# Delta rule: level masks applied to X on its way out of PSUM, minus one on the diagonal of A, and rounds of twelve sub-steps

**Profile.** The page is one execution under the profiler, slowest core; times in us unless marked ns, Lnnn a source line. Parts: engine busy times, 40 slices in busy tenths (PEclk is TensorE's granted clock), DMA queues, the critical chain, the costliest instruction groups (busy, mean ns, idle before and its releaser), DMA issues. The chain is left out here.

```text
span 1719.2 us, 26231 instructions; the slowest of 8 cores (1703.5 to 1719.2 us)
## 1 busy us (share of the span) xinstructions
PE 1457.5 (85%) x9996; PEld 1326.3 (77%) x9996; DVE 1143.7 (67%) x2025; ACT 901.5 (52%) x1498; POOL 352.7 (21%) x383
## 2 busy tenths in 40 slices
PE   2569999999599999814988988988988859699997
PEld 1269999999598888604888888888888759588885
DVE  2727777777448898854687667758776546676664
ACT  4415555554459889843555555555555444732222
POOL 0000000000000000004576555656655400000000
PEclk9789999999799999957999989999998979899999
DMA  8234445443332223015300030022020076167873
GB/s 253 101 113 131 166 153 154 156 166 125 119 96 77 68 84 95 16 28 169 123 14 16 14 117 17 13 68 69 10 50 2 1 220 205 53 206 249 246 250 116
DMA packets 70763, 186.00 MB, mean 108 GB/s; under 512 B 12576, under 2 KB 35760, under 8 KB 67440
## 3 DMA queue, kind: packets, MB, share of 16 engines
q1 hardware_dynamic: 59744, 158.00, 29.7%
q10 hardware_dynamic: 10896, 26.33, 4.2%
HBM read 162.72 MB, written 21.58 MB: 107 GB/s over the span
## 5 line engine op out<-in xcount | busy, mean ns | idle before, releaser
L1458 POOL TENSOR_TENSOR d_am<-d_at,d_level 128x512 fp32r<-128x512 f32 (+1 forms) x224 | 253.7, 1149 | 553.5 <-DVE d_at L1701 450.5
L456 PE MATMUL p_ps_d<-u_hi,p_w_hi 128*128 128x396 f32 (+3 forms) x672 | 208.8, 311 | 32.7 <-DVE p_w_lo L323 32.7
L456 PE MATMUL p_ps_d<-u_hi,p_w_lo 128*128 128x396 f32 (+3 forms) x672 | 207.0, 308 | 0.0
L456 PE MATMUL p_ps_d<-u_lo,p_w_hi 128*128 128x396 f32 (+3 forms) x672 | 206.3, 307 | 0.0
L1892 ACT ACTIVATE d_ut<-d_ps_u 128x512 fp32r<-128x512 f32 (+1 forms) x192 | 109.3, 571 | 151.3 <-PE d_ps_u L1571 118.7
L1716 DVE TENSOR_TENSOR d_tt<-d_tt,d_ps_x 128x512 fp32r<-128x512 f32 (+1 forms) x192 | 121.1, 648 | 95.5 <-PE d_ps_x L1566 95.4
L1887 ACT ACTIVATE d_xs<-d_ps_x 128x512 fp32r<-128x512 f32 x224 | 121.8, 571 | 96.0 <-PE d_ps_x L1554 60.5
L999 PE MATMUL l_ps_d<-u_hi,l_w_hi 128*128 128x256 f32 (+3 forms) x448 | 141.5, 316 | 13.1 <-DVE l_w_lo L323 13.1
L456 PEld LDWEIGHTS p_ps_d<-u_hi,p_w_hi 128*128 128x128 f32 x672 | 126.9, 189 | 33.1 <-DVE p_w_lo L323 32.8
L999 PE MATMUL l_ps_d<-u_hi,l_w_lo 128*128 128x256 f32 (+3 forms) x448 | 135.7, 303 | 0.0
L999 PE MATMUL l_ps_d<-u_lo,l_w_hi 128*128 128x256 f32 (+3 forms) x448 | 135.1, 302 | 0.0
(11 more groups left out here) (315 smaller groups left out, 3663.2 us busy)
## 6 DMA issues: line engine op xcount, KB each, us to landing
m_raw<-in_w_up SPq DMA_DIRECT2D x43, 512.0 KB, 5.7
p_raw<-in_w_in SPq DMA_DIRECT2D x32, 512.0 KB, 3.9
p_ada_w<-in_w_ada SPq DMA_DIRECT2D x16, 1024.0 KB, 5.7
l_raw<-in_w_in SPq DMA_DIRECT2D x32, 512.0 KB, 3.9
merge_raw<-in_w_up SPq DMA_DIRECT2D x21, 512.0 KB, 5.7
m_raw<-in_w_down SPq DMA_DIRECT2D x20, 512.0 KB, 4.6
a_ada_w<-in_w_ada SPq DMA_DIRECT2D x8, 1024.0 KB, 16.7
d_rbt<-decay_scratch SPq DMA_DIRECT2D x60, 128.0 KB, 4.1
```

What stands on the lines that cost most here:

```text
L456: mm = e.matmul(ps_d[no % 3][:, 0:width], wt[:, slot, k, :], u[:, k, c0:c0 + width], start=(i == 0), stop=(i == 3 * KT - 1))
L1458: e.tensor_tensor(by_two(am[place_of(rnd, half)][:, l % 2], n), by_two(at[place_of(rnd, half)], n), spread(level_mask[:, s:s + n // 2, l, :]),
```

**Starting point.**

| what | before |
|---|---|
| device time, median of 3 (lowest to highest) | 1724.19 us (1721.86 to 1735.19) |
| the profiled execution: its own time | 1721.02 us |
| its span on the slowest core (all cores) | 1719.2 us (1703.5 to 1719.2) |
| TensorE busy over the span | 1457.5 us, 85% |
| VectorE | 1143.7 us, 67% |
| ScalarE | 901.5 us, 52% |
| GpSimd | 352.7 us, 21%, all of it between about 780 and 1380 us |

**Reference program.**

```python
def delta_rule_chunked(q, k, v, g, beta):
    ...
    decay = jnp.exp(jnp.where(incl, g[..., :, None] - g[..., None, :], -jnp.inf))
    k_beta = k * beta[..., None]
    lower = jnp.where(strict, jnp.einsum('...ik,...jk->...ij', k_beta, k) * decay, 0.0)
    t_inv = lax.linalg.triangular_solve(eye + lower, jnp.broadcast_to(eye, lower.shape),
                                        left_side=True, lower=True, unit_diagonal=True)
    w = t_inv @ (k_beta * jnp.exp(g)[..., None])
    u = t_inv @ (v * beta[..., None])
    attn = jnp.where(incl, jnp.einsum('...ik,...jk->...ij', q, k) * decay, 0.0)

    def step(state, xs):
        qc, kc, uc, wc, ac, gc = xs
        v_new = uc - wc @ state
        out = (qc * jnp.exp(gc)[..., None]) @ state + ac @ v_new
        g_last = gc[..., -1:]
        state = state * jnp.exp(g_last)[..., None] + jnp.einsum(
            '...ck,...cv->...kv', kc * jnp.exp(g_last - gc)[..., None], v_new)
        return state, out
```

**Patch.** A gets minus one on its diagonal (GpSimd, once for each inversion), and the masks are turned once at the start so that they too carry minus one there. X is now A by T with no mask on A; the mask is put on X as VectorE takes it out of PSUM, and it leaves an identity in X. So the products X by U give the whole new T and U: the products by the identity that added the old ones go, as do the addition of T on VectorE and the transpose ahead of the Newton step, and U gets a product at level six as well. ScalarE copies T and U out of PSUM, and the final U (before on VectorE). The exponents' difference moves to GpSimd (two instructions for each group), and one instruction on VectorE takes the minimum where there were up to four. A round has 12 sub-steps and an inversion 18; groups start 6 sub-steps apart, so all that are under way are at a product for X, or all at products for T and U, in the same sub-step. The outputs of a chunk are added one sub-step later, and the clearing of the state moves to GpSimd.

```diff
-SUBSTEPS = 13
+SUBSTEPS = 12
 STEP_AT = (0, 4, 8)
 
-DEPTH = 19
-LEAD = (19, 26)
+DEPTH = 18
+LEAD = (18, 24)
 SETS = 3
 
-K_A, K_FIRST, K_TURN, K_LEVEL, K_ATT, K_NEXT, K_NEXT_EXP, K_LOW, K_R, K_U = 0, 2, 4, 5, 7, 11, 12, 15, 17, 18
+K_A, K_FIRST, K_TURN, K_LEVEL, K_LOW, K_ATT, K_DIFF, K_NEXT, K_NEXT_EXP, K_R, K_U = 0, 2, 3, 4, 6, 7, 10, 11, 12, 16, 17
...
+        def turn_masks(e, lo, hi, done):
+
+            n = hi - lo
+            e.tensor_tensor(level_mask[:, lo:hi, 1:], base[:, 1:].unsqueeze(1).broadcast_to([P, n, LEVELS - 1, P]), level_mask[:, lo:hi, 1:],
+                            ALU.subtract).then_inc(done, 1)
+            e.tensor_tensor(level_mask[:, lo:hi, 0], level_mask[:, lo:hi, 0], sh.ident.unsqueeze(1).broadcast_to([P, n, P]),
+                            ALU.subtract).then_inc(done, 1)
...
-            def level(rnd, half, l):
+            def unit(rnd, half):
                 n = len(lanes(rnd, half))
-                s = mask_set(rnd, half)
...
-                e.tensor_tensor(by_two(am[place_of(rnd, half)][:, l % 2], n), by_two(at[place_of(rnd, half)], n), spread(level_mask[:, s:s + n // 2, l, :]),
-                                ALU.mult).then_inc(am_ok[half], 1)
+                e.tensor_tensor(at[place_of(rnd, half)][:, 0:n], at[place_of(rnd, half)][:, 0:n], sh.ident.unsqueeze(1).broadcast_to([P, n, P]),
+                                ALU.subtract).then_inc(unit_ok[half], 1)
+
+            def differences(rnd, half):
+
+                e.wait_ge(rb_in[place_of(rnd, half)], rows_loaded(rnd, half))
+
+                wait_earlier(e, at_ok, rnd, half, 1, 1)
...
+                got = lanes(rnd, half)
+                for x in range(0, len(got), 2):
+                    hd, d, c = got[x]
+                    g = column(rnd, hd, d)
+                    of = sh.gcol[:, c:c + 2, g:g + 1] if got[x + 1][2] != c else sh.gcol[:, c, g:g + 2].unsqueeze(2)
+                    y = e.tensor_tensor(dec[place_of(rnd, half)][:, x:x + 2], rbt[place_of(rnd, half)][:, x:x + 2], of.broadcast_to([P, 2, P]), ALU.subtract)
+                y.then_inc(diff_ok[half], 1)
...
-                    level(rnd, half, 0)
-                    level(rnd, half, 1)
-                if k == K_FIRST:
-                    if own(rnd):
-                        strict_a(rnd, half)
-                    level(rnd, half, 2)
-                if k in range(K_LEVEL + 1, K_LEVEL + 9, 2):
-                    level(rnd, half, (k - K_LEVEL - 1) // 2 + 3)
+                    unit(rnd, half)
                 if k == K_LOW:
                     low_a(rnd, half)
+                if k == K_DIFF and rnd + 1 < ROUNDS:
+                    differences(rnd + 1, half)
...
             def level_x(rnd, half, l):
-                e.wait_ge(am_ok[half], 7 * rnd + l + 1)
+                if l == 1:
+                    e.wait_ge(ah_ok[half], rnd + 1)
 
                 e.wait_ge(tt_ok[half], 7 * rnd + l)
                 n = len(lanes(rnd, half))
                 for x in range(n):
-                    mm = e.matmul(of4(ps_x[place_of(rnd, half)])[:, x:wide(x, n)], am[place_of(rnd, half)][:, l % 2, x], tt[place_of(rnd, half)][:, x:wide(x, n)], start=True, stop=True)
+                    mm = e.matmul(of4(ps_x[place_of(rnd, half)])[:, x:wide(x, n)], ah[place_of(rnd, half)][:, x], tt[place_of(rnd, half)][:, x:wide(x, n)], start=True, stop=True)
                 mm.then_inc(x_ps[half], 1)
 
             def level_t(rnd, half, l):
...
                 for x in range(n):
                     mm = e.matmul(of4(ps_x[place_of(rnd, half)])[:, x:wide(x, n)], ut[place_of(rnd, half)][:, x], xs[place_of(rnd, half)][:, x:wide(x, n)], start=True, stop=True)
                 mm.then_inc(t_ps[half], 1)
-                if l < LEVELS - 1:
-                    add_identity_product(ps_u[place_of(rnd, half)], 0, ut[place_of(rnd, half)], n)
-                    for x in range(n):
-                        mm = e.matmul(q(ps_u[place_of(rnd, half)], x), xs[place_of(rnd, half)][:, x], ut[place_of(rnd, half)][:, x], start=False, stop=(x == n - 1))
-                    mm.then_inc(u_ps[half], 1)
+                for x in range(n):
+                    mm = e.matmul(q(ps_u[place_of(rnd, half)], x), xs[place_of(rnd, half)][:, x], ut[place_of(rnd, half)][:, x], start=True, stop=True)
+                mm.then_inc(u_ps[half], 1)
 
             def newton_r(rnd, half):
 
                 n = len(lanes(rnd, half))
                 e.wait_ge(tt_ok[half], 7 * rnd + 7)
-                e.wait_ge(ut_ok[half], 6 * rnd + 5)
+                e.wait_ge(al_ok[half], rnd + 1)
                 for x in range(n):
-                    tr = e.matmul(of4(ps_u[place_of(rnd, half)])[:, x:wide(x, n)], tt[place_of(rnd, half)][:, x], sh.ident_r[:, 0:wide(x, n) - x], start=True, stop=True)
-                tr.then_inc(u_ps[half], 1)
-                e.wait_ge(ah_ok[half], rnd + 1)
-                e.wait_ge(al_ok[half], rnd + 1)
-                e.matmul(ps_x[place_of(rnd, half)][:, 0:n * P], sh.ident_r[:, 0], sh.ident_r[:, 0].unsqueeze(1).broadcast_to([P, n, P]), start=True, stop=False)
-                add_identity_product(ps_x[place_of(rnd, half)], 1, tt[place_of(rnd, half)], n, first=False)
-                for x in range(n):
-                    e.matmul(q(ps_x[place_of(rnd, half)], x), ah[place_of(rnd, half)][:, x], tt[place_of(rnd, half)][:, x], start=False, stop=False)
-                    mm = e.matmul(q(ps_x[place_of(rnd, half)], x), al[place_of(rnd, half)][:, x], tt[place_of(rnd, half)][:, x], start=False, stop=(x == n - 1))
+                    e.matmul(q(ps_x[place_of(rnd, half)], x), ah[place_of(rnd, half)][:, x], tt[place_of(rnd, half)][:, x], start=True, stop=False)
+                    mm = e.matmul(q(ps_x[place_of(rnd, half)], x), al[place_of(rnd, half)][:, x], tt[place_of(rnd, half)][:, x], start=False, stop=True)
                 mm.then_inc(x_ps[half], 1)
 
             def newton_u(rnd, half):
                 n = len(lanes(rnd, half))
                 e.wait_ge(xs_ok[half], 7 * rnd + 7)
                 e.wait_ge(ut_ok[half], 6 * rnd + 6)
-                add_identity_product(ps_x[place_of(rnd, half)], 0, ut[place_of(rnd, half)], n)
                 for x in range(n):
-                    mm = e.matmul(q(ps_x[place_of(rnd, half)], x), xs[place_of(rnd, half)][:, x], ut[place_of(rnd, half)][:, x], start=False, stop=(x == n - 1))
+                    mm = e.matmul(q(ps_x[place_of(rnd, half)], x), xs[place_of(rnd, half)][:, x], ut[place_of(rnd, half)][:, x], start=True, stop=True)
                 mm.then_inc(uf_ps[half], 1)
...
             def exponents(rnd, half):
...
-                                               in1=off[:, mask], op0=ALU.subtract, op1=ALU.min)
...
+                e.wait_ge(diff_ok[half], rnd + 1)
+                e.tensor_tensor(by_two(dec[place_of(rnd, half)], n), by_two(dec[place_of(rnd, half)], n), spread(off[:, mask:mask + n // 2]),
+                                ALU.min).then_inc(dd_ok[half], 1)
...
             def first_u(rnd, half):
                 n = len(lanes(rnd, half))
-                e.wait_ge(am_ok[half], 7 * rnd + 1)
+                s = mask_set(rnd, half)
+                e.wait_ge(unit_ok[half], rnd + 1)
+                if rnd == 0:
+                    e.wait_ge(turned, 2)
+                if rnd == 1:
+                    e.wait_ge(turned_rest, 2)
 
                 wait_earlier(e, uf_ps, rnd, half, 1, 1)
-                e.tensor_tensor(ut[place_of(rnd, half)][:, 0:n], am[place_of(rnd, half)][:, 0, 0:n].bitcast(F32), sh.ident.unsqueeze(1).broadcast_to([P, n, P]),
-                                ALU.add).then_inc(u1_ok[half], 1)
-
-            def add_t(rnd, half, l):
+                e.tensor_tensor(by_two(ut[place_of(rnd, half)], n), by_two(at[place_of(rnd, half)], n), spread(level_mask[:, s:s + n // 2, 0, :]),
+                                ALU.mult).then_inc(u1_ok[half], 1)
+
+            def mask_x(rnd, half, l):
+
                 n = len(lanes(rnd, half))
-                e.wait_ge(t_ps[half], 6 * rnd + l)
-                e.tensor_tensor(tt[place_of(rnd, half)][:, 0:n], tt[place_of(rnd, half)][:, 0:n].bitcast(F32), of4(ps_x[place_of(rnd, half)])[:, 0:n], ALU.add).then_inc(tt_ok[half], 1)
+                s = mask_set(rnd, half)
+                e.wait_ge(x_ps[half], 7 * rnd + l)
+                e.tensor_tensor(by_two(xs[place_of(rnd, half)], n), by_two(of4(ps_x[place_of(rnd, half)]), n), spread(level_mask[:, s:s + n // 2, l, :]),
+                                ALU.mult).then_inc(xs_ok[half], 1)
+
+            def add_twice(rnd, half):
+                n = len(lanes(rnd, half))
+                e.wait_ge(x_ps[half], 7 * rnd + 7)
+                e.tensor_tensor(xs[place_of(rnd, half)][:, 0:n], of4(ps_x[place_of(rnd, half)])[:, 0:n], twice[:].unsqueeze(1).broadcast_to([P, n, P]),
+                                ALU.add).then_inc(xs_ok[half], 1)
...
-                if k in range(K_LEVEL + 1, K_R, 2):
```

(114 more changed lines are left out.)

**Estimate beforehand.** The prediction took TensorE in the delta rule, with sub-step order and hand-offs, as the bound. 85 us of removed TensorE work, less 15 us or so of added waiting, led to 1654 us, range 1620 to 1692 us.

**After the run.** Run time went down by 5.8%.

The kernel now takes 1626.11 us, median of four runs (1624.55 to 1629.82), against 1723.38 us before (four runs): a ratio of 0.9425, with a 95% interval of 0.938 to 0.9469, or 97 us less. The forecast was 1654 us in a range of 1620 to 1692 us. Where in one execution the cores of one die show a lower granted clock and take over 1% longer than those of the other die, it is left out of the times given here (once for the exponents whole on VectorE, once for the unlike products at 12 sub-steps, once for the kernel before).

A forecast was written before the change was run, and what follows sets the result against it.

The forecast's parts named there:

- What bounds the kernel where the change acts: Delta rule: TensorE nearest its limit, busy 370.9 of 420 us; order of sub-steps and hand-offs set the remaining 49 us.
- The sum of TensorE's work: Delta rule: removed products' rows 98.4 us less 12.9 us for a sixth U product, scaled for overlap: 85 us per stage.
- I expect TensorE to wait longer: Delta rule: bunched VectorE masks and ScalarE copies make TensorE wait, giving back 15 us or so of the 85.
- VectorE's lower load: VectorE keeps its load roughly, masking replacing an equal-sized addition, and drops some with shorter exponents; no time gain was given.
- The sub-steps: Stage of about 610 us: 216 sub-steps for 234 at unchanged length give 8%, 47 us, the low side of the gain.
- The bad case: Bunched VectorE and ScalarE loads stretch sub-step pairs to 6 us: stage 648 us, kernel about 1755; slower by over 1%: 0.05.
- The total: Whole kernel: 1654 us, range 1620 to 1692 us; chance of faster by over 1% 0.89.

The follow-up runs named there:

- the unlike products at 12 sub-steps: New kernel with leads 18 and 23 in place of 18 and 24, one group at X while the other is at T and U: 1643.00 us.

**Why the prediction was right, with two terms of its sum wrong in opposite ways.**

**The main cause.** At each level the inversion forms X (A by T) and multiplies T and U by it. The kernel is 97 us faster for two reasons of like size. TensorE has less to do in the stage where it sets the pace: with the removed products issued again as dead work the kernel took 1680.57 us, so they are worth 54.5 us. And TensorE waits less: with those products back it still was 42.0 us faster than before, and its idle time in the level stretch (from the first product for X to the last product for T) was 23.3 us against 67.1. The old products, masks and additions on the round of twelve sub-steps gave only 11.9 us of that. The new products and hand-offs (T copied by ScalarE, X masked by VectorE) in a round of 13 sub-steps took 1659.30 us, 63.3 us less than before, which leaves about 9 us for less waiting if their work is worth 54.5 us there too. So schedule and hand-offs gave 12 and 9 us each by itself, and 42 together.

**What bounds the kernel where the change acts: right.** It was said that TensorE was nearest to its limit there, with hand-offs for the remainder. It was busy 502 of 569 us and is now busy 445 of 470.

**The sum of TensorE's work: right in mechanism, too large.** The forecast took the rows of the removed products less a sixth product for U, scaled them by busy time over the sum of all rows, and had 85 us for the stage. Busy time fell by 57.4 us. A matmul's row holds time in which the next one already runs, and one factor for all rows doesn't fit: a 128x512 identity product had a mean of 449 ns, the scaling made it about 330 ns, and the timelines with and without it differ by 0.24 us. In addition the products for U that followed it had hidden part of their cost behind it: their mean went from 267 to 284 ns. The granted clock in the stretch also fell from 0.96 to 0.94; if all busy time scaled with it, that would be an estimated 9 us (445 * (1 - 0.94/0.96)), which no run here isolates. A fuller TensorE is not the reason by itself: its share rose from 88% to 95%, but with the old products issued again it was 96% and the clock 0.96, and with the new products in 13 sub-steps it was 90% and the clock 0.94. Why the clock was lower with the new products stays open.

**"I expect TensorE to wait longer", 15 us given back: wrong, with the wrong sign.** Bunching VectorE's masks in even sub-steps and ScalarE's copies in odd ones was read as a load that makes TensorE wait. Idle time went from 67.1 to 25.5 us instead. What counted was not how much an engine has to do in a sub-step, but what stands ahead of the one operation that TensorE waits for. The Trainium skill, "PSUM — Partial Sum Buffer", section "Engine vs sequencer instructions", says that the queues of ScalarE, VectorE and GpSimd are strictly first in, first out; the traces agree: with the inversions moved by one sub-step VectorE stood up to 4.5 us at one residual while masks were due behind it. In the new kernel the two masks come first on VectorE in their sub-step, and the residual behind them finds its products done: it waited 0.5 us in all. When only the inversions were moved one sub-step against the states, with the same work and all groups still at the same kind of product, VectorE waited 56.5 us at the residual and 36.3 us at the new state, TensorE's wait for masked X went from 9.7 to 30.3 us, and the kernel took 24.6 us more. This shows that the order is worth that much with the new hand-offs.

Why the old hand-offs gained so little from the schedule is a reading of waits and was not tested. Their additions to T fall in odd sub-steps, behind the state work of the even ones; VectorE waited 41.6 us at the residual, and TensorE 39.5 us for T, against 3.6 us with the same products under the new hand-offs. But in the kernel before TensorE waited 39.2 us for T with only 21.8 us of VectorE at the residual, so the wait there doesn't follow the residual alone. Neither T on ScalarE by itself nor the old products moved by one sub-step against the states was tried, and how the 30 us by which the new hand-offs beat the old ones on the same schedule, with the same products (1680.57 against 1710.70 us), divide between who copies T, which operation leads VectorE's sub-step, and the masks that went from GpSimd to VectorE stays open.

**VectorE's lower load: worth little where it was tested.** The forecast gave it no term in its sum. VectorE's busy time fell by 76 us in the stretch; with the exponents whole on VectorE again 15.3 us of them came back, and the kernel took 3.9 us (0.2%) more. Of the rest, the new schedule with the old products had 46 us (VectorE busy 351 us instead of 397), and that kernel gained 11.9 us in all. No run put back the whole 76 us.

**The sub-steps: wrong as a price.** The forecast said that 216 in place of 234 at an unchanged length would give 47 us. The new schedule with the old products gave 11.9 us: TensorE's busy time in the stretch stayed (500.2 us against 501.9), so each sub-step got longer. With the new products, going back to 13 sub-steps, where groups under way are at different products, cost 33.2 us. Keeping 12 sub-steps but letting one group be at a product for X while the other is at products for T and U cost 16.9 us, part of it a buffer conflict of that run's own. How the 33.2 us split between phase (whether all groups are at the same kind of product) and length (the number of sub-steps) is not settled.

**The bad case.** The forecast's sum for it, 648 in place of 610 us of stage, gives 1762 us with the 1724 us of before, not the 1755 it names. It did not come: TensorE's waits fell.

**The total, in part by luck.** The two errors offset each other: 28 us too much from work (85 against 57) and 57 us too little from waiting (15 given back against 42 gained). Their sum is the 29 us by which the stretch fell more than the forecast's 70 us, and the measured time lies near the low end of the range, 6 us inside it. With the work priced rightly and the waiting as forecast, the gain would have been 42 us (57 - 15) and the time about 1682 us; with the work as forecast and the waiting as it came it would have been 127 us (85 + 42) and about 1597 us, outside the range.

**What to carry to other kernels.**

In a pipeline of in-order queues, where each stage of the work has its sub-step, look at each engine that the bottleneck waits for and ask what stands ahead of that operation in its queue, and whether that is ready: the same operations one sub-step apart were worth 24.6 us. Price a removed matmul by the distance between its neighbours' starts in the timeline, not by its row. A schedule change and a change of who hands what to whom can each look small alone, so test them together as well.

**What the runs showed of the hardware.**

VectorE's exponents (SBUF in and out) took very different times for the same instruction, by what GpSimd did meanwhile. Groups by line (busy us, mean ns | idle before); in the kernel before, in its level stretch:

```profile
L1689 DVE SCALAR_TENSOR_TENSOR d_dec<-d_rbt,gcol,d_off 128x128 f32<-128x128 f32 x112 | 82.2, 790 | 0.0
```

and with the new schedule and the old products, in its level stretch:

```profile
L1693 DVE SCALAR_TENSOR_TENSOR d_dec<-d_rbt,gcol,d_off 128x128 f32<-128x128 f32 x112 | 35.6, 376 | 0.0
```

GpSimd had the same masks in both (343 us busy in the stretch), and only their place against the exponents differs. In the trace of the kernel before, the 46 of all 120 exponents that met no GpSimd instruction took 336 to 351 ns, and the 73 that shared over 30% of their time with one had a median of 1244 ns. The Trainium skill, "SBUF — State Buffer", section "SBUF: two separate sides", says that VectorE and GpSimd share a pair of SBUF ports under an exclusive lock, held for a whole instruction, and that one with two SBUF inputs can block there; a mean of 790 against 376 ns, and the split by overlap, agree with it, though no run here isolates the lock. With the new schedule VectorE's busy time fell by 46 us (397 to 351), as much as these exponents lost (82.2 to 35.6), and the kernel gained 11.9 us in all: busy time off the critical path was worth little here.

Four 128x128 products for U (0.45 us from first start to the next group) took as long as four 128x256 products for T (0.46 us) in the new kernel, so at these sizes the narrower product saved next to nothing.
